# A hybrid decoder layer on eight cores: the per-layer-embedding and final-norm tail of each token group is put into the next group's up-projection loop

## The chip, the cores and the metric

The kernel runs on all 8 NeuronCores of one Trainium2 chip. Every core runs the same program on 2 of the 16 sequences of 2048 tokens; no core talks to another. The metric is the device time of the slowest core, in microseconds (us), lower is better.

## The reference, cut to what matters

Each sequence goes through a mixer (short convolution beside sparse attention), which the change does not touch, and then through this, for h of 2048 x 1024:

```
h = h + mixed @ w_out                                  # 1024 x 1024
u = causal_dwconv(rms_norm(h, g_ffn) @ w_up, w_conv)   # 1024 x 5632, width-3 conv over time
u_gate, u_val = split(u)
h = h + (silu(u_gate) * u_val) @ w_down                # 2816 x 1024
ple_gate = sigmoid(rms_norm(h, g_ple) @ w_ple_gate)    # 1024 x 1024
h = h + ple_gate * (p @ w_ple_proj)                    # p is 2048 x 256
out = rms_norm(h, g_final)
```

Everything after the mixer's `mixed` works token by token, except that the convolution needs the last two tokens before a group.

## The kernel before, in words

For each of its two sequences a core runs `phase1` (mixer; it leaves `mixedT` in SBUF) and `phase2` (the lines above), with a barrier behind each. `phase2` takes the 2048 tokens in four groups (`gi`) of 512 tokens, each of four tiles (`t4`) of 128 tokens on the partitions. A group runs in four stages, in this order of the program:

- **Front.** For each tile: load x into `h[t4]`, 16 matmuls with `w_out` (two halves of 512 columns, 8 chunks each), two adds into `h`, and `rmsnorm_T`: on ScalarE a Square with a sum, a Sqrt, on VectorE a reciprocal, on ScalarE a scaled copy to bf16 (`xs`), 8 transposes on TensorE into the one transpose bank `PB`, and one multiply on VectorE into `nT`.
- **Up loop.** 22 steps `f`. `up_head(f)` loads 2 x 256 KB of `w_up` into one of four buffers `wub`, does 16 matmuls of 128x512 into a pair of PSUM banks (three pairs in turn) and copies them on ScalarE to `abuf`. `up_mid(f-1)` and `up_tail(f-2)`, written behind `up_head(f)`, do the convolution (ScalarE twice, VectorE four times), the Silu and the product, and write `actT`.
- **Down loop.** 2 halves x 22 steps: one load of 128 KB of `w_down` into one of eight buffers `wdb`, 4 matmuls.
- **Tail.** Four tiles of `rmsnorm_T` with the load of p, its copy, 2 transposes and a copy to `ppT`; then 8 pieces (tile, half) of 8+2 matmuls, a Sigmoid, a multiply and an add; then four final norms (Square, Sqrt, reciprocal, one multiply by VectorE into `outt`) and the store of 512 KB each.

No planner orders the work. Each engine runs its instructions strictly in the order in which the program lists them, and each instruction first waits for what it depends on. All loads and stores of these stages are issued by one queue, SyncE's (SP). A transfer waits there for its conditions, with all later ones behind it. Dependencies are by named resource: both loads of one `wub` buffer write the same name (`('wub', k)`), so the second one waits until the first has landed.

Almost all instructions are issued by helpers, so rows show the helpers' lines: L268 is a matmul, L271 a transpose, L274 a ScalarE operation, L277 a two-tensor operation of VectorE, L280 a scalar-tensor-tensor one, L289 a copy, L292 a reciprocal, L298 a DMA. In the rows `pb` are the seven matmul banks, `pbt` is `PB`, and `arena` is all of SBUF.

Of the kernel before, what the change touches and what calls it, by code (L numbers as in the profile page):

```python
# [222 lines left out]
def build_program(debug=None):  # L223
# [458 lines left out]
    def phase2(s):  # L682
        state['off'] = base_off
        h = [carve([128, D], F32) for _ in range(4)]
# [29 lines left out]

        for gi in range(CFG['ng2']):
            g0 = gi * 512
            for t4 in range(4):
                tok = slice(g0 + t4 * 128, g0 + (t4 + 1) * 128)
                dma('sp', h[t4], dr['x'][s, tok, :], r=[], w=[('h', t4)])
                for half in range(2):  # L720
                    pk = ck['pp'] % 4; ck['pp'] += 1
# [4 lines left out]
                    tt('dve', hs, P[pk], hs, ALU.add, r=[('P', pk), ('h', t4)], w=[('h', t4)])
                if t4 >= 1:
                    rmsnorm_T(h[t4 - 1], ('h', t4 - 1), g_ffn, 'g_ffn', slice((t4 - 1) * 128, t4 * 128))
            rmsnorm_T(h[3], ('h', 3), g_ffn, 'g_ffn', slice(3 * 128, 4 * 128))
            def up_head(f):  # L730
                k = ck['u'] % 4; ck['u'] += 1
                dma('sp', wub[k][:, :, 0:128], w_up_v[:, :, f * 128:(f + 1) * 128], r=['w_up_bf'], w=[('wub', k)])
                dma('sp', wub[k][:, :, 128:256], w_up_v[:, :, DFF + f * 128:DFF + (f + 1) * 128], r=['w_up_bf'], w=[('wub', k)])
                pg = (ck['pp'] % 3) * 2; ck['pp'] += 1
                us = []
                for hv in range(2):
                    pk = pg + hv
                    for kc in range(8):
                        mm(P[pk], lhsT=wub[k][:, kc, hv * 128:(hv + 1) * 128], rhs=nT[:, kc, :], start=(kc == 0), stop=(kc == 7),
                           r=[('wub', k), ('nT', 0)], w=[('P', pk)])  # L740
                    a = ck['ab'] % 4; ck['ab'] += 1
                    us.append((a, hv * NF + f, pk))
                for (a, fi, pk) in us:
                    act(abuf[a][:, 2:514], P[pk], AF.Copy, r=[('P', pk)], w=[('abuf', a)])
                    cp('dve', abuf[a][:, 0:2], hal[:, fi, :], r=['hal'], w=[('abuf', a)])
                return us

            def up_mid(us):
                for (a, fi, pk) in us:
                    act(ub[a], abuf[a][:, 0:512], AF.Copy, r=[('abuf', a), 'cwf'], w=[('ub', a)], scale=cwf[:, 0, fi:fi + 1])  # L750
                    cp('dve', hal[:, fi, :], abuf[a][:, 512:514], r=[('abuf', a)], w=['hal'])
                for tap in (1, 2):
                    for (a, fi, pk) in us:
                        stt('dve', ub[a], abuf[a][:, tap:tap + 512], cwf[:, tap, fi:fi + 1], ub[a], ALU.mult, ALU.add,
                            r=[('abuf', a), 'cwf', ('ub', a)], w=[('ub', a)])

            def up_tail(f, us):
                q = ck['sg'] % 2; ck['sg'] += 1
                act(sg[q], ub[us[0][0]], AF.Silu, r=[('ub', us[0][0])], w=[('sg', q)])
                tt('dve', actT[:, f, :], sg[q], ub[us[1][0]], ALU.mult, r=[('sg', q), ('ub', us[1][0])], w=['actT'])  # L760

            hist = {}
            for f in range(NF + 2):
# [4 lines left out]
                if 0 <= f - 2 < NF:  # L768
                    up_tail(f - 2, hist[f - 2])
            for half in range(2):  # L770
                banks = [0, 1, 2, 3] if half == 0 else [4, 5, 6, 0]
# [6 lines left out]
                for t4 in range(4):  # L778
                    hs = h[t4][:, half * 512:(half + 1) * 512]
                    tt('dve', hs, P[banks[t4]], hs, ALU.add, r=[('P', banks[t4]), ('h', t4)], w=[('h', t4)])  # L780
            for t4 in range(4):
                tok = slice(g0 + t4 * 128, g0 + (t4 + 1) * 128)
                rmsnorm_T(h[t4], ('h', t4), g_ple, 'g_ple', slice(t4 * 128, (t4 + 1) * 128))
                kp = t4 % 2
                dma('sp', pt[kp], dr['p'][s, tok, :], r=[], w=[('pt', kp)])
                act(pbf[kp], pt[kp], AF.Copy, r=[('pt', kp)], w=[('pbf', kp)])
                for c in range(2):
                    tr(PBa[:, c * 128:(c + 1) * 128], pbf[kp][:, c * 128:(c + 1) * 128], r=[('pbf', kp)], w=['PB'])
                cp('dve', ppT[:, :, t4 * 128:(t4 + 1) * 128], PBa[:, 0:256].rearrange("p (c t) -> p c t", c=2), r=['PB'], w=['ppT'])
# [60 lines left out]
```

How the kernel before makes its waits and increments, by code:

```python
            def f(eng):  # L128
                waited = {}
                cnt = {}
                for op in sched.eng_list[ename]:
                    need = {}
                    for d in op.deps:
                        k = sched.ops[d].comp
                        need[k[:3]] = max(need.get(k[:3], 0), k[3])
                    if op.dma and op.dk >= NDSEM:
                        key = ('d', ename, op.dk % NDSEM)
                        need[key] = max(need.get(key, 0), 16 * (op.dk // NDSEM))
                    for key, val in need.items():
                        if waited.get(key, 0) >= val:
                            continue
                        waited[key] = val
                        eng.wait_ge(sems[key], val)
                    if op.emit is None:
                        if op.sig:
                            eng.drain().then_inc(sems[op.comp[:3]], 1)
                        continue
                    ins = op.emit(eng)
                    if op.dma:
                        ins.then_inc(sems[op.comp[:3]], 16)
                        cnt[op.dk % NDSEM] = cnt.get(op.dk % NDSEM, 0) + 1
                    elif op.sig:
                        ins.then_inc(sems[op.comp[:3]], 1)
                for i, c in cnt.items():
                    key = ('d', ename, i)
                    if waited.get(key, 0) < 16 * c:
                        eng.wait_ge(sems[key], 16 * c)
```

## Time and profile before

| | |
|---|---|
| median of 2 runs | 4453.1 us (4437.8 and 4468.4) |
| profiled execution, its own time | 4407.9 us |
| its span, slowest core (3) | 4406.4 us; all cores 4373.0 to 4406.4 |
| TensorE busy | 3012.1 us, 68% |
| VectorE, ScalarE busy | 1663.8 us (38%), 1717.0 us (39%) |
| chain that ended last | TensorE 51%, VectorE 13%, ScalarE 12%, DMA 12%, issue 9% |
| phase2 of the first sequence | x loaded at 1318 us, last store at about 2240 us |

The shares are means over stages that differ: the attention part of phase1 has no DMA and a TensorE at half clock, while a group of phase2 takes about 228 us of four unlike stages. The profiled execution lies 45 us (1.0%) below the median of the timed runs. Times are read below from the second and third group's borders of the first sequence on core 3 (1493 to 1728 us).

### The profile page before, as it was taken

The numbers are of one execution on the slowest core, as the hardware profiler recorded it, in microseconds if no ns is written. First come the engines' busy times: TensorE is split into PE (matmuls) and PEld (weight loads), VectorE is DVE, ScalarE is ACT, GpSimd is POOL, SyncE is SP. The second block draws the span as 40 slices with busy tenths as digits, with TensorE's granted clock in tenths as the row PEclk, the third lists the DMA queues.
The fourth block names the chain that finished last, engine by engine and source line by source line (L and its number), as shares of the span: only waits on it lengthen the run. The fifth ranks groups of instructions, "written<-read, shape, count | busy, mean of one in ns | idle before, by whom it ended". The sixth has DMA issues, their size and how long they took to land.

```text
span 4406.4 us, 48183 instructions; the slowest of 8 cores (4373.0 to 4406.4 us)
## 1 busy us (share of the span) xinstructions
PE 3012.1 (68%) x13438; PEld 1211.0 (27%) x13438; DVE 1663.8 (38%) x4046; ACT 1717.0 (39%) x2887; POOL 50.6 (1%) x65
## 2 busy tenths in 40 slices
PE   0774567787767777767737845777778576767686
PEld 0332122222223333323313322222222232333332
DVE  0452322211116464645525523222111173737373
ACT  1531333334425353534444313333343253526252
POOL 0001000000000000000000000000000000000000
PEclk9986555555558888888968955555555698989798
DMA  7756940000024242433336520000000343434342
GB/s 93 130 104 69 109 62 1 1 1 1 1 49 112 71 123 79 108 94 99 102 94 112 115 13 1 1 1 1 1 1 1 89 108 91 100 99 98 93 103 72
DMA packets 738757, 286.28 MB, mean 65 GB/s; under 512 B 665312, under 2 KB 719584, under 8 KB 737824
## 3 DMA queue, kind: packets, MB, share of 16 engines
q1 hardware_dynamic: 690608, 251.09, 23.8%
q0 software_dynamic: 47888, 32.12, 7.4%
q8 instruction: 115, 1.88, 0.2%
q14 instruction: 146, 1.20, 0.1%
HBM read 298.47 MB, written 44.61 MB: 78 GB/s over the span
## 4 chain that ended last, share of the span: by engine, by line
PE 51%; DVE 13%; ACT 12%; DMA 12%; issue 9%; SPq 2%; DVEq 1%; ACTq 0%; POOL 0%; PEldq 0%; POOLq 0%; PEld 0%
PE pb L268 48%; ACT arena L274 9%; DMA arena<-w_up_bf 6%; DVE arena L280 6%; DVE arena L277 4%; PE pbt L271 3%; ACT L274 3%; SPq L298 2%; DVE arena L292 1%; DMA arena<-x 1%; DVE arena L284 1%; DMA arena<-w_in_bf 1%; DMA arena<-w_conv_mix 1%; DMA arena<-w_ffn_conv 1%; DVE arena L289 1%
## 5 line engine op out<-in xcount | busy, mean ns | idle before, releaser
L268 PE MATMUL pb<-arena 128*128 128x512 bf16 (+4 forms) x12414 | 2901.2, 381 | 504.1 <-ACT arena L274 164.7
L268 PEld LDWEIGHTS pb<-arena 128*128 128x128 bf16 (+2 forms) x12414 | 1126.6, 109 | 2249.9 <-issue 1489.7
L274 ACT ACTIVATE arena<-pb 128x512 bf16<-128x512 f32 (+4 forms) x1512 | 857.3, 574 | 1608.7 <-PE pb L268 1398.3
L274 ACT ACTIVATE arena<-arena 128x512 f32<-128x512 f32 (+4 forms) x1072 | 689.9, 687 | 836.3 <-DVE arena L277 575.0
L271 PE MATMUL pbt<-arena 128*128 128x128 bf16 (+1 forms) x1024 | 129.9, 277 | 875.3 <-ACT arena L274 597.4
L280 DVE SCALAR_TENSOR_TENSOR arena<-arena 128x512 f32<-128x512 f32 (+2 forms) x832 | 595.3, 768 | 42.5 <-ACT arena L274 19.7
L277 DVE TENSOR_TENSOR arena<-pb,arena 128x512 f32<-128x512 f32 (+2 forms) x548 | 317.1, 593 | 668.7 <-PE pb L268 379.3
L284 DVE TENSOR_SCALAR arena<-pb 128x4 f32<-128x4 f32 x192 | 31.2, 162 | 1114.6 <-PE pb L268 1114.6
L271 PEld LDWEIGHTS pbt<-arena 128*128 128x128 bf16 (+1 forms) x1024 | 86.5, 121 | 930.1 <-issue 924.7
L277 DVE TENSOR_TENSOR arena<-arena 128x512 bf16<-128x512 f32 (+4 forms) x674 | 295.7, 439 | 46.7 <-DVE arena L277 0.7
L274 ACT ACT_TABLE_LOAD x139 | 178.3, 1283 | 222.1 <-PE pb L268 131.9
L277 DVE TENSOR_TENSOR arena<-pbt,arena 128x1024 bf16<-128x1024 bf16 (+1 forms) x128 | 139.7, 1092 | 250.3 <-PE pbt L271 246.7
L292 DVE RECIPROCAL arena<-arena 128x4 f32<-128x4 f32 (+2 forms) x360 | 86.4, 240 | 345.6 <-ACT arena L274 324.8
L289 DVE COPY arena<-arena 128x2 f32<-128x2 f32 x768 | 128.9, 168 | 165.3 <-ACT arena L274 124.2
L280 DVE SCALAR_TENSOR_TENSOR arena<-pb,arena 128x32 f32<-128x32 f32 x192 | 48.1, 250 | 20.8 <-DVE arena L280 0.7
L295 POOL MEMSET arena<- 128x32 bf16 (+5 forms) x18 | 15.8, 975 | 3106.6 <-DVEq L146 1672.1
L289 DVE COPY arena<-pbt 32x128 bf16<-32x128 bf16 (+1 forms) x96 | 22.9, 239 | 55.9 <-PE pbt L271 55.9
L274 ACT ACTIVATION_READ_ACCUMULATOR arena<-arena 128x1 f32 x160 | 30.2, 189 | 0.0
L284 DVE TENSOR_SCALAR arena<-pb,arena 128x32 f32<-128x32 f32 x64 | 16.1, 251 | 7.0 <-DVE arena L292 0.3
L284 DVE TENSOR_SCALAR arena<-arena 128x32 f32<-128x32 f32 x64 | 15.5, 241 | 7.0 <-DVE arena L616 0.3
L616 DVE MAX8 arena<-arena 128x8 f32<-128x32 f32 x64 | 12.5, 195 | 7.0 <-DVE arena L277 0.5
L286 DVE TENSOR_SCALAR arena<-arena 128x32 bf16<-128x32 f32 x64 | 11.6, 182 | 7.1 <-DVE arena L284 0.5
(16 smaller groups left out, 36.7 us busy)
## 6 DMA issues: line engine op xcount, KB each, us to landing
arena<-w_up_bf SPq DMA_DIRECT2D x352, 256.0 KB, 3.7
arena<-w_down_bf SPq DMA_DIRECT2D x352, 128.0 KB, 2.2
arena<-w_in_bf SPq DMA_DIRECT2D x132, 256.0 KB, 3.6
arena<-x SPq DMA_DIRECT2D x64, 512.0 KB, 5.2
out<-arena SPq DMA_DIRECT2D x32, 512.0 KB, 2.7
w_up_bf<-w_up POOLq DMA_DIRECT2D x2, 5632.0 KB, 66.0
arena<-w_in_bf SPq DMA_DIRECT2D x64, 128.0 KB, 2.9
w_in_bf<-w_in POOLq DMA_DIRECT2D x5, 1136.0 KB, 50.2
```

Of the source, the lines that this page charges most:

```text
L268: S.add('pe', lambda e: e.matmul(o, lhsT=lhsT, rhs=rhs, start=start, stop=stop, **kw), r=r, w=w)
L271: S.add('pe', lambda e: e.transpose(out=o, in_=in_, identity=ident), r=list(r) + ['ident'], w=w)
L274: S.add('act', lambda e: e.activation(out=o, in_=in_, func=func, **kw), r=r, w=w)
L277: S.add(eng, lambda e: e.tensor_tensor(out=o, in0=a, in1=b, op=op), r=r, w=w)
L280: S.add(eng, lambda e: e.scalar_tensor_tensor(out=o, in0=a, scalar=sc, in1=b, op0=op0, op1=op1), r=r, w=w)
L284: S.add(eng, lambda e: e.tensor_scalar(out=o, in0=a, scalar1=s1, scalar2=None, op0=op0), r=r, w=w)
L286: S.add(eng, lambda e: e.tensor_scalar(out=o, in0=a, scalar1=s1, scalar2=s2, op0=op0, op1=op1), r=r, w=w)
L289: S.add(eng, lambda e: e.tensor_copy(out=o, in_=a), r=r, w=w)
L292: S.add('dve', lambda e: e.reciprocal(out=o, in_=a), r=r, w=w)
L295: S.add(eng, lambda e: e.memset(o, v), r=(), w=w)
L298: S.add(eng, lambda e: e.dma_start(out=o, in_=in_, **kw), r=r, w=w, dma=True)
L616: S.add('dve', lambda e: e.max(out=top8, in_=score), r=['score'], w=['top8'])
```

## The change

The tail of a group is no longer run behind its down loop. `tail_stages` cuts it into 16 functions: `s1(t4)` (norm, transposes, p), `s2(t4, half)` (one piece of the gate and projection), `s3(t4)` (final norm and store). They go on a list, `pend2`, and the up loop of the **next** group runs one of them at the end of each of its steps 0 to 15, in the order s1(0), s1(1), s2(0,0), s2(0,1), s1(2), s3(0), s2(1,0), s2(1,1), s1(3), s3(1), s2(2,0), s2(2,1), s3(2), s2(3,0), s2(3,1), s3(3). The last group's list is run in the same order behind its down loop. So that two groups can be alive, there are two sets of four `h` tiles; to pay for them, `wdb` has four buffers in place of eight, and the final norm is written in place instead of to `outt`. The normed tiles of the tail go to the second `nT` buffer, with a name for each tile.

```diff
-        h = [carve([128, D], F32) for _ in range(4)]
+        hsets = [[carve([128, D], F32) for _ in range(4)] for _ in range(2)]
-        wdb = [carve([128, 512], BF16) for _ in range(8)]
+        wdb = [carve([128, 512], BF16) for _ in range(4)]
-        outt = [carve([128, D], F32) for _ in range(2)]
...
+            def s1(t4):
+                def f():
+                    tok = slice(g0 + t4 * 128, g0 + (t4 + 1) * 128)
+                    rmsnorm_T(h[t4], ('h', gi % 2, t4), g_ple, 'g_ple', slice(t4 * 128, (t4 + 1) * 128), nb=1, nres=('nT1', t4))
+                    kp = t4 % 2
+                    dma('sp', pt[kp], dr['p'][s, tok, :], r=[], w=[('pt', kp)])
+                    act(pbf[kp], pt[kp], AF.Copy, r=[('pt', kp)], w=[('pbf', kp)])
+                    for c in range(2):
+                        tr(PBa[:, c * 128:(c + 1) * 128], pbf[kp][:, c * 128:(c + 1) * 128], r=[('pbf', kp)], w=['PB'])
+                    cp('dve', ppT[:, :, t4 * 128:(t4 + 1) * 128], PBa[:, 0:256].rearrange("p (c t) -> p c t", c=2), r=['PB'], w=[('ppT', t4)])
...
+            def s3(t4):
+                def f():
...
+                    act(junk, h[t4], AF.Square, r=[hr], w=['junk', ('ss', k)], scale=1.0 / 32, accum_out=ss[k])
+                    act(rr[k], ss[k], AF.Sqrt, r=[('ss', k)], w=[('rr', k)], bias=EPS, scale=1.0)
+                    recip(rr[k], rr[k], r=[('rr', k)], w=[('rr', k)])
+                    stt('dve', h[t4], h[t4], rr[k], gfin, ALU.mult, ALU.mult, r=[hr, ('rr', k), 'gfin'], w=[hr])
+                    dma('sp', out[s, tok, :], h[t4], r=[hr], w=[])
...
+            return [s1(0), s1(1), s2(0, 0), s2(0, 1), s1(2), s3(0), s2(1, 0), s2(1, 1), s1(3), s3(1),
+                    s2(2, 0), s2(2, 1), s3(2), s2(3, 0), s2(3, 1), s3(3)]
...
             for f in range(NF + 2):
...
                     up_tail(f - 2, hist[f - 2])
+                pop2()
+            while pend2:
+                pop2()
...
-                    k = ck['d'] % 8; ck['d'] += 1
+                    k = ck['d'] % 4; ck['d'] += 1
...
+            pend2.extend(tail_stages(gi, h))
+        while pend2:
+            pop2()
```

The first place is the SP queue at a border between two groups and in the up loop behind it. Ahead of the change it holds, behind the down loop's loads:

```order
L298 DMA arena<-w_down_bf 128x512 x44
L298 DMA arena<-p 128x256 x4
L298 DMA out<-arena 128x1024 x4
L298 DMA arena<-x 128x1024 x4
L298 DMA arena<-w_up_bf 128x8x128 x44
```

With the change the same stretch, up to step 9 of the loop, reads:

```order
L298 DMA arena<-x 128x1024 x4
L298 DMA arena<-w_up_bf 128x8x128 x2
L298 DMA arena<-p 128x256
L298 DMA arena<-w_up_bf 128x8x128 x2
L298 DMA arena<-p 128x256
L298 DMA arena<-w_up_bf 128x8x128 x6
L298 DMA arena<-p 128x256
L298 DMA arena<-w_up_bf 128x8x128 x2
L298 DMA out<-arena 128x1024
L298 DMA arena<-w_up_bf 128x8x128 x6
L298 DMA arena<-p 128x256
L298 DMA arena<-w_up_bf 128x8x128 x2
```

The x loads of the next group have moved ahead of the stores, and each store now stands between the `w_up` loads of its own step and those of the next one. The second place is one such store with what each transfer waits for (`d_sp_N`: an earlier transfer of this queue, `s_pe_0`, `s_dve_0`, `s_act_0`: TensorE, VectorE, ScalarE), in the kernel with the change:

```order
L298 DMA arena<-p 128x256 [waits d_sp_1,s_act_0,d_sp_11]
L298 DMA arena<-w_up_bf 128x8x128 [waits d_sp_3,s_pe_0,d_sp_12]
L298 DMA arena<-w_up_bf 128x8x128 [waits d_sp_12,d_sp_13]
L298 DMA out<-arena 128x1024 [waits s_dve_0,d_sp_14]
L298 DMA arena<-w_up_bf 128x8x128 [waits d_sp_6,s_pe_0]
L298 DMA arena<-w_up_bf 128x8x128 [waits d_sp_15]
```

The store of tile 0 waits for VectorE; the two loads of step 6 stand behind it, and the second of them waits for the first. The third place is TensorE in the same loop. Each removed row is one stage of the group before, 40 transposes in one block; the new rows have ten transposes behind the 16 matmuls of each of the steps 0, 1, 4 and 8:

```order
-L268 MATMUL pb<-arena 128x512 x528
-L271 MATMUL pbt<-arena 128x128 x40
-L268 MATMUL pb<-arena 128x512 x112
+L268 MATMUL pb<-arena 128x512 x16
+L271 MATMUL pbt<-arena 128x128 x10
+L268 MATMUL pb<-arena 128x512 x16
+L271 MATMUL pbt<-arena 128x128 x10
+L268 MATMUL pb<-arena 128x512 x68
+L271 MATMUL pbt<-arena 128x128 x10
+L268 MATMUL pb<-arena 128x512 x84
+L271 MATMUL pbt<-arena 128x128 x10
+L268 MATMUL pb<-arena 128x512 x456
```

The transposes that stood in one block between the down loop and the gate's matmuls now stand between the matmuls of neighbouring steps of the up loop; the number of matmuls is the same.

## Rows read from the trace of the kernel before

**Rows 1.** Busy time by stage: tail, front, up loop, down loop.
```profile
core 3: us, PE busy (x) PEld busy (x) DVE busy (x) ACT busy (x) POOL busy (x), PEclk, DMA share, GB/s
1499.90:1549.90 50.00, 31.45 (x153) 14.85 (x152) 23.75 (x40) 24.52 (x43) 0.00 (x0) 0.80 0.07 27
1549.90:1583.20 33.30, 12.55 (x64) 6.36 (x65) 11.95 (x17) 9.69 (x16) 0.00 (x0) 0.69 0.56 158
1583.20:1687.80 104.60, 80.09 (x352) 33.82 (x353) 85.25 (x198) 66.26 (x111) 0.00 (x0) 0.94 0.45 101
1687.80:1728.30 40.50, 40.47 (x176) 17.73 (x176) 2.99 (x5) 0.00 (x0) 0.00 (x0) 0.94 0.43 124
```
**Rows 2.** Chain of waits at the border of two groups: start, length, what.
```profile
1551.69 4.83 DMA arena<-x
...
1556.62 0.70 DVE arena L277
```
**Rows 3.** Timeline of the tail: start, length, engine, what, [idle before, releaser].
```profile
1500.24 1.06 ACT L274 ACTIVATE arena<-arena 128x1024 bf16<-128x1024 f32 x1 [42.20 <-DVE arena L277]
...
1501.47 1.28 ACT L274 ACT_TABLE_LOAD   x1
1502.76 0.21 ACT L274 ACTIVATE arena<-arena 128x1 f32<-128x1 f32 x1
...
1504.62 0.88 PE L271 MATMUL pbt<-arena 128*128 128x128 bf16 x8 [4.69 <-ACT arena L274]
...
1507.09 0.37 PE L271 MATMUL pbt<-arena 128*128 128x128 bf16 x2 [1.58 <-DVE arena L277]
...
1521.78 19.16 PE L268 MATMUL pb<-arena 128*128 128x512 bf16 x80
...
1526.77 0.60 ACT L274 ACTIVATE arena<-pb 128x512 f32<-128x512 f32 x1
1527.47 0.69 DVE L277 TENSOR_TENSOR arena<-pb,arena 128x512 f32<-128x512 f32 x1 [5.09 <-ACT arena L274]
...
1541.10 1.05 ACT L274 ACTIVATE arena<-arena 128x1024 bf16<-128x1024 f32 x1
...
1544.18 1.28 DVE L280 SCALAR_TENSOR_TENSOR arena<-arena 128x1024 f32<-128x1024 f32 x1
...
1545.55 5.99 SPq L298 DMA_DIRECT2D out<-arena  x4
```
**Rows 4.** Timeline of one step of an up loop, same columns.
```profile
1427.79 1.26 ACT L274 ACTIVATE arena<-pb 128x512 f32<-128x512 f32 x2 [1.29 <-DVE arena L280]
1428.17 0.68 DVE L277 TENSOR_TENSOR arena<-arena 128x512 bf16<-128x512 f32 x1
...
1428.23 3.61 PE L268 MATMUL pb<-arena 128*128 128x512 bf16 x16 [0.78 <-DMA arena<-w_up_bf]
...
1428.95 1.84 ACT L274 ACTIVATE arena<-arena 128x512 f32<-128x512 f32 x3
...
1429.80 2.74 DVE L280 SCALAR_TENSOR_TENSOR arena<-arena 128x512 f32<-128x512 f32 x4
1432.08 1.26 ACT L274 ACTIVATE arena<-pb 128x512 f32<-128x512 f32 x2 [1.29 <-DVE arena L280]
```
**Rows 5.** The w_up loads of the up loop: starts, and time to landing.
```profile
L298 SPq DMA_DIRECT2D arena<-w_up_bf x36: 359/360/1164, 1588.7 to 1669.4; - x36
...
DMA to landing us min/median/max: 3.1/3.6/4.7
```
**Rows 6.** What SP waited for in 1588 to 1670: us in total, times, longest.
```profile
SPq L143 <- DMA arena<-w_up_bf: 61.4, 18, 4.3
```
**Rows 7.** Timeline of TensorE, end of the up loop.
```profile
1673.10 3.61 PE L268 MATMUL pb<-arena 128*128 128x512 bf16 x16 [0.86 <-DMA arena<-w_up_bf]
1687.80 12.41 PE L268 MATMUL pb<-arena 128*128 128x512 bf16 x46 [11.09 <-DVE arena L277]
```
**Rows 8.** Busy time in two stretches behind idle time of TensorE, columns as Rows 1.
```profile
1505.00:1525.40 20.40, 8.44 (x46) 4.53 (x45) 6.27 (x11) 7.88 (x15) 0.00 (x0) 0.50 0.05 14
1583.20:1586.80 3.60, 3.59 (x9) 1.33 (x10) 0.00 (x0) 0.00 (x0) 0.00 (x0) 0.51 0.00 0
```
**Rows 9.** The w_down loads of the down loop: time to landing.
```profile
DMA to landing us min/median/max: 1.9/2.2/3.7
```

More of the change, by code:

```diff
@@ L713, in phase2, with up_head @@
         ck = {'u': 0, 'd': 0, 'pp': 0, 'ab': 0, 'o': 0, 'sg': 0}
+        def up_head(f):
+            k = ck['u'] % 4; ck['u'] += 1
+            dma('sp', wub[k][:, :, 0:128], w_up_v[:, :, f * 128:(f + 1) * 128], r=['w_up_bf'], w=[('wub', k)])
+            dma('sp', wub[k][:, :, 128:256], w_up_v[:, :, DFF + f * 128:DFF + (f + 1) * 128], r=['w_up_bf'], w=[('wub', k)])
+            pg = (ck['pp'] % 3) * 2; ck['pp'] += 1
+            us = []
+            for hv in range(2):
+                pk = pg + hv
+                for kc in range(8):
+                    mm(P[pk], lhsT=wub[k][:, kc, hv * 128:(hv + 1) * 128], rhs=nT[:, kc, :], start=(kc == 0), stop=(kc == 7),
+                       r=[('wub', k), ('nT', 0)], w=[('P', pk)])
+                a = ck['ab'] % 4; ck['ab'] += 1
+                us.append((a, hv * NF + f, pk))
+            for (a, fi, pk) in us:
+                act(abuf[a][:, 2:514], P[pk], AF.Copy, r=[('P', pk)], w=[('abuf', a)])
+                cp('dve', abuf[a][:, 0:2], hal[:, fi, :], r=['hal'], w=[('abuf', a)])
+            return us
@@ new lines, in up_mid @@
+        def up_mid(us):
+            for (a, fi, pk) in us:
+                act(ub[a], abuf[a][:, 0:512], AF.Copy, r=[('abuf', a), 'cwf'], w=[('ub', a)], scale=cwf[:, 0, fi:fi + 1])
+                cp('dve', hal[:, fi, :], abuf[a][:, 512:514], r=[('abuf', a)], w=['hal'])
+            for tap in (1, 2):
+                for (a, fi, pk) in us:
+                    stt('dve', ub[a], abuf[a][:, tap:tap + 512], cwf[:, tap, fi:fi + 1], ub[a], ALU.mult, ALU.add,
+                        r=[('abuf', a), 'cwf', ('ub', a)], w=[('ub', a)])
@@ L725, in phase2 @@
                     hs = h[t4][:, half * 512:(half + 1) * 512]
-                    tt('dve', hs, P[pk], hs, ALU.add, r=[('P', pk), ('h', t4)], w=[('h', t4)])
+                    tt('dve', hs, P[pk], hs, ALU.add, r=[('P', pk), hr], w=[hr])
                 if t4 >= 1:
[L728 to L760, printed above, removed]
+                    rmsnorm_T(h[t4 - 1], ('h', gi % 2, t4 - 1), g_ffn, 'g_ffn', slice((t4 - 1) * 128, t4 * 128))
+            rmsnorm_T(h[3], ('h', gi % 2, 3), g_ffn, 'g_ffn', slice(3 * 128, 4 * 128))
             hist = {}
@@ L779, in phase2 @@
                     hs = h[t4][:, half * 512:(half + 1) * 512]
[L780 to L789, printed above, removed]
@@ L804, in phase2 @@
-            for t4 in range(4):
-                tok = slice(g0 + t4 * 128, g0 + (t4 + 1) * 128)
-                k = cnt['n'] % 2; cnt['n'] += 1
-                o = ck['o'] % 2; ck['o'] += 1
-                act(junk, h[t4], AF.Square, r=[('h', t4)], w=['junk', ('ss', k)], scale=1.0 / 32, accum_out=ss[k])
-                act(rr[k], ss[k], AF.Sqrt, r=[('ss', k)], w=[('rr', k)], bias=EPS, scale=1.0)
-                recip(rr[k], rr[k], r=[('rr', k)], w=[('rr', k)])
-                stt('dve', outt[o], h[t4], rr[k], gfin, ALU.mult, ALU.mult, r=[('h', t4), ('rr', k), 'gfin'], w=[('outt', o)])
-                dma('sp', out[s, tok, :], outt[o], r=[('outt', o)], w=[])
+                    tt('dve', hs, P[banks[t4]], hs, ALU.add, r=[('P', banks[t4]), ('h', gi % 2, t4)], w=[('h', gi % 2, t4)])
```

52 lines of the change are left out of this document (35 added, 17 removed).

## The prediction

> **What bounds the kernel now.** I read the busy time by stage first. Of the 228 us of a group, the tail takes 50, the front 33, the up loop 104.6 and the down loop 40.5 [rows 1]. In the down loop TensorE is busy throughout; in the tail it is busy for 31 of 50 us, so up to 19 us are idle there, and the front has 21 more. The chain of waits shows that the front's first add waits for x, which SP could issue only behind the last store; it starts at 1556.6, 56.7 us behind the end of the down loop [rows 2].
>
> The question is what the up loop has to spare. One step takes 4.29 us from ScalarE's copies to the next copies; VectorE's four operations (2.74) and its product (0.68) plus small copies fill it, and TensorE needs only 3.61 [rows 4]. But there is a second bound, just as near. Of the 36 loads of `w_up` from 1588.7 to 1669.4, SP waited 18 times, 61.4 us in all, for a load to land [rows 5, 6]: the second half of a buffer waits for the first. That makes (80.7 - 3.9) / 17 = 4.5 us per step, and TensorE's last 16 matmuls start when the last load lands [rows 7]. So loads come just in time, and from the first load to its matmuls two landings in a row must pass, about 8 us (0.4 issue + 3.7 + 0.1 + 3.7, from the median of 3.6).
>
> **What goes.** The tail leaves the path, and x is loaded during the down loop. In place of 1556.6 the adds can begin about 2.5 us behind the down loop, when VectorE's four last adds are done and the first `w_out` product exists: 54 us. The front's matmuls lose the cover they had, but now find a TensorE at full clock: 52 to 58 in all, I take **55 us** a group.
>
> **What the up loop gets.** The work alone is little (rival 1). What counts is order. Each engine takes the program's order, so TensorE reaches the transposes of step f behind the matmuls of step f, and goes on to step f+1 only behind them; their input is made by ScalarE and VectorE at the end of their own step f. I count from the end of TensorE's 16 matmuls of a step to the start of the next ones.
>
> - *s1* (steps 0, 1, 4, 8). From the Square to the transposes took 4.4 us with a table load, and from there to the end of the second transposes 2.8 [rows 3]: 7.2, or 5.9 where the Sqrt table is still loaded. Ahead of the Square stand the last copy (0.7) and ScalarE's three operations (1.84) [rows 4]. Step 0: 0.7 + 5.9 = 6.6. Step 1: 0.7 + 1.2 + 5.9 + 0.8 (the reciprocal waits behind VectorE's four) = 8.6. Steps 4 and 8: 0.7 + 1.8 + 7.2 = 9.7.
> - *s3* (5, 9, 12, 15). ScalarE: 0.7 + 1.8, a table load of 1.28 to come back to Silu, then from Square to the store's issue 4.45 (1541.10 to 1545.55) [rows 3]: 8.2. The loads of step f+1 stand in SP behind this store, so none of them is issued earlier, and 8.0 us pass until they have landed: gap 16.2. In steps 12 and 15 the load for Silu may be unneeded (Sigmoid ran last, no row shows whether the two share a table): 15.5.
> - *s2* (eight steps). 10 matmuls of 0.226 = 2.3 us each; the step is then TensorE's, 5.9 us, as VectorE has 4.3 + 1.4.
> - *Restart.* Behind the tail's idle time the granted clock was 0.50 (1.2 GHz), and at the up loop's start 0.51, with 9 matmuls in 3.6 us [rows 8]. So the 16 matmuls behind a long gap take 3.6 + 7 x 0.226 = 5.2 us, not 3.6.
>
> The loop, added up: step 0, 5.2 + 6.6 = 11.8; step 1, 5.2 + 8.6 = 13.8; steps 2 and 3, 5.2 + 3.6 + 4.6 = 13.4; step 4, 3.6 + 9.7 = 13.3; step 5, 5.2 + 16.2 = 21.4; 6 and 7, 13.4; 8, 13.3; 9, 21.4; 10 and 11, 13.4; 12, 3.6 + 15.5 = 19.1; 13 and 14, 13.4; 15, 19.1; then five more loads of 4.5, the last 3.6 and the 11.1 us until the down loop [rows 7], 37.2. Sum **224 us** against 104.6: 119.4 more, and 64.4 net of the 55. There are 3 such borders in each of two sequences: 6 x 64.4 = 386 us.
>
> A rule speaks on the table loads. Rows 3 show 1.28 us for one, and the Sqrt starts 0.01 us behind it. The Trainium skill (ScalarE: Activation LUTs, What ACT_TABLE_LOAD costs) gives about 2.66 us for a switch, a drain of 1.38 included, and asks to batch functions by set, which this order undoes; the trace does not show that drain. By the page the sum would be some 100 us higher (below).
>
> **Smaller terms.** The last group's tail, twice, runs behind its down loop in the new order: 9 table loads where there were 3, 6 x 1.28 = 7.7, partly under matmuls, and two more places where transposes wait behind Sigmoids. Bounds 0 and 13, I take 7, so 14. `wdb` with 4 buffers: a load is issued when the matmuls four steps back are done and needed three steps of 0.92 us = 2.8 later [rows 1]; it lands in 2.2, at most 3.7 [rows 9]. The median fits, so only late ones show: 0 to 4 us a down loop, I take 1, so 8 for eight. The p loads and double `h` set cost nothing: their buffers were freed steps or a group before; if not, a p load holds SP for one landing. Sum 386 + 14 + 8 = **+408 us**.
>
> The profiled execution took 4407.9, so the profiled one of the changed kernel would take 4816. The timed median lies 45 above; I predict **4861 us**.
>
> **Rivals.**
> 1. *Faster: the tail hides.* If TensorE keeps a lead over ScalarE (three PSUM pairs would allow two steps) and its transposes find their input ready, a group pays only VectorE's added work, 4 x 1.6 (the wait of 1.58 for it ahead of the second transposes) + 8 x 1.4 (two of 0.69) + 4 x 1.3 = 23 us [rows 3], and gains 55: 6 x -32 + 22 = -170, 4283 us. It decides as soon as all added gaps stay under 55 us a group. For it: TensorE idles only 0.8 us a step at full lead. Against: TensorE cannot pass a transpose in order, and the p and store transfers share SP with `w_up`. 5%.
> 2. *Same: SP is no bound.* If the weights of the steps behind a store are in SBUF already, each of the four s3 gaps shrinks from about 16 to 2 us, 57 less: 64.4 - 57 = 8 a group, 6 x 8 + 22 = +70, 4523 us. Against: the queue's order shows the loads behind the store. 7%.
> 3. *Every table switch costs a drain as well.* Ten switches a group lie on the path above; at 1.38 us more each 6 x 14, and 17 in the two last tails: 4962 us. The rule is the page's of above; rows 3 speak against it. 4%.
> 4. My forecast, 84%.
>
> **Range.** Low end of the forecast, a group: landings of 3.1 in the eight pairs of loads -5, and -2 in the last steps; restarts at full clock -11; tables -1; saving 58, -3: -22, six times -132; no smaller terms, -22; runs at the profiled level, -45: 4662. High end: landings of 4.7, +13; saving 52, +3; a table load in each s2 step and in 12 and 15, +4; half clock for half of the gate's matmuls, +10: +30, six times +180, small terms +30: 5071. These do not all meet; I take **4660 to 5030**, which leaves out rivals 1 and 2 and the far edge, about 2 in 10. A measurement here tells 2% (89 us) from no change. Faster 0.05, same 0.07, slower 0.88.
>
> **What would show it.** Up loop of the second to fourth group near 224 us, that of the first unchanged near 105. SP waiting for VectorE four times a loop, each followed by TensorE waiting for `w_up`, 14 to 17 us idle. Ten transposes with 6 to 10 us of idle TensorE ahead. Mean granted clock of that loop under 0.8 instead of 0.94. From the down loop's end to the first up matmul about 28 us instead of 83. The first thing to fail would be the s3 gap: if TensorE finds the weights of steps 6, 10, 13 and 16 waiting, I am wrong by some 340 us.

## The result: 11% slower

| | before | changed |
|---|---|---|
| median of all timed runs | 4443.6 us (10 runs) | 4926.4 us (11 runs) |
| ratio | | 1.1126, 95% interval 1.1067 to 1.1185 |
| profiled execution, span of the slowest core | 4406.4 us | 4906.4 us |
| mean granted clock of that core | 0.714 | 0.692 |
| ScalarE table loads | 139 | 307 |

The prediction was 4861 us, 4660 to 5030, slower with a chance of 0.88. The ratio leaves out executions in which one die was disturbed by a lower clock; the medians hold them.

Where the 500 us of span went is read from TensorE's order of work, which is the same in every execution: the start of the first matmul of each stage. Means per stage of the slowest core, in us:

| stage | how many | before | changed | difference in all |
|---|---|---|---|---|
| from the down loop's end to the next up loop (before: tail and front) | 6 | 84.0 | 30.5 | -320 |
| up loop with deferred work | 6 | 106.2 | 233.0 | +761 |
| up loop of the first group | 2 | 104.9 | 104.5 | -1 |
| down loop | 8 | 40.2 | 44.1 | +31 |
| tail of the last group, to TensorE's last matmul | 2 | 40.9 | 51.2 | +21 |

The sum is +491 of the 500. The rest lies outside these stages: 19 us more ahead of `phase2`, in a part that the change does not touch (the first load of `w_out` is issued at 1305.4 us instead of 1286.2, at a mean granted clock of 0.60 instead of 0.63 until then), and 9 less in the fronts of the two first groups. The change does what it says, the border of two groups shrinks by 53.5 us, and the loop that takes the work in grows by 127.

The busy time by stage of the changed kernel shows how (an up loop with deferred work, and the down loop behind it; columns as in [rows 1]).

```profile
1548.40:1781.84 233.44, 119.83 (x473) 49.75 (x473) 108.42 (x234) 122.38 (x179) 0.00 (x0) 0.75 0.23 53
1781.84:1826.47 44.63, 41.92 (x176) 17.03 (x176) 2.95 (x5) 0.00 (x0) 0.00 (x0) 0.94 0.46 131
```

Against the third line of [rows 1], VectorE has 23 us more and ScalarE 56 us more, but neither is busy for much over half of the 233 us, nor is TensorE. No engine is full: the loop waits. The timeline of TensorE in this loop has all of it (start, length, what, idle time before and who ended it):

```profile
1548.40 5.21 PE L268 MATMUL pb<-arena 128*128 128x512 bf16 x16 [1.65 <-DVE arena L277]
1557.29 0.61 PE L271 MATMUL pbt<-arena 128*128 128x128 bf16 x8 [3.67 <-ACT arena L274]
1559.37 0.37 PE L271 MATMUL pbt<-arena 128*128 128x128 bf16 x2 [1.48 <-DVE arena L277]
1559.54 6.48 PE L268 MATMUL pb<-arena 128*128 128x512 bf16 x16
1571.66 1.01 PE L271 MATMUL pbt<-arena 128*128 128x128 bf16 x8 [5.64 <-ACT arena L274]
1574.15 0.37 PE L271 MATMUL pbt<-arena 128*128 128x128 bf16 x2 [1.48 <-DVE arena L277]
1574.31 17.15 PE L268 MATMUL pb<-arena 128*128 128x512 bf16 x68
1600.45 1.01 PE L271 MATMUL pbt<-arena 128*128 128x128 bf16 x8 [8.98 <-ACT arena L274]
1603.04 0.37 PE L271 MATMUL pbt<-arena 128*128 128x128 bf16 x2 [1.58 <-DVE arena L277]
1603.21 5.14 PE L268 MATMUL pb<-arena 128*128 128x512 bf16 x16
1624.25 17.75 PE L268 MATMUL pb<-arena 128*128 128x512 bf16 x68 [15.90 <-DMA arena<-w_up_bf]
...
1676.33 17.32 PE L268 MATMUL pb<-arena 128*128 128x512 bf16 x68 [17.11 <-DMA arena<-w_up_bf]
1710.64 17.23 PE L268 MATMUL pb<-arena 128*128 128x512 bf16 x68 [17.00 <-DMA arena<-w_up_bf]
1744.72 12.94 PE L268 MATMUL pb<-arena 128*128 128x512 bf16 x48 [16.86 <-DMA arena<-w_up_bf]
```

The 16 matmuls of steps 0 and 1 are each followed by a wait for ScalarE, ten transposes, and only then the next 16; the same comes in steps 4 and 8. Behind steps 5, 9, 12 and 15, which end in a store, TensorE waits 16 to 17 us for `w_up`, 66.9 us in all.

The chain of waits through the first of these four, in the changed kernel, shows the order in which it is made up:

```profile
1611.57 1.68 ACT arena L274 x3
...
1613.32 1.28 ACT L274
...
1615.18 1.30 DVE arena L280
...
1616.60 0.35 SPq L298
...
1617.10 3.79 DMA arena<-w_up_bf
...
1620.95 3.16 DMA arena<-w_up_bf
...
1624.25 6.09 PE pb L268 x14
```

Silu and Square on ScalarE, the table load for Sqrt, VectorE's final multiply, the store's issue on SP, and then the two `w_up` loads of the next step one behind the other, 7.0 us. In the same loop SP waited as follows:

```profile
SPq L143 <- DVE arena L280: 121.0, 4, 46.8
SPq L143 <- DMA arena<-w_up_bf: 59.7, 18, 3.9
```

Four waits for VectorE, one for each store. In those 121 us SP issued nothing, although for some 110 of them the buffer of the next `w_up` loads was free: only in the first 10 us of the first wait was TensorE still at the step that had used it last.

### The profile page after: what moved, and what is told of

Same layout as the page of the kernel before. It is cut to its first block, busy times and chain, and to the rows that moved or that the text cites. A ratio compares the mean times of both kernels' runs of the same rounds, so it can differ in the third digit from the quotient of the medians.

```text
span 4906.4 us, 47931 instructions; the slowest of 8 cores (4854.3 to 4906.4 us)
## 1 busy us (share of the span) xinstructions
PE 3127.0 (64%) x13438; PEld 1230.8 (25%) x13438; DVE 1664.4 (34%) x4046; ACT 1929.2 (39%) x3055; POOL 50.5 (1%) x65
## 4 chain that ended last, share of the span: by engine, by line
PE 51%; ACT 16%; DMA 12%; DVE 11%; issue 8%; SPq 2%; DVEq 1%; ACTq 0%; POOL 0%; PEldq 0%; POOLq 0%; PEld 0%
PE pb L268 49%; ACT arena L274 11%; DMA arena<-w_up_bf 6%; ACT L274 5%; DVE arena L280 4%; DVE arena L277 3%; PE pbt L271 2%; SPq L298 2%; DMA arena<-w_down_bf 2%; DVE arena L292 1%; DVE arena L284 1%; DMA arena<-w_conv_mix 1%; DMA arena<-w_ffn_conv 1%; DMA arena<-w_in_bf 1%; DVEq L143 1%
## 5 line engine op out<-in xcount | busy, mean ns | idle before, releaser
L268 PE MATMUL pb<-arena 128*128 128x512 bf16 (+4 forms) x12414 | 3024.4, 393 | 841.1 <-DMA arena<-w_up_bf 431.3
L268 PEld LDWEIGHTS pb<-arena 128*128 128x128 bf16 (+2 forms) x12414 | 1149.9, 111 | 2676.5 <-issue 2054.7
L274 ACT ACTIVATE arena<-pb 128x512 bf16<-128x512 f32 (+4 forms) x1512 | 846.2, 573 | 1946.6 <-PE pb L268 1866.0
L284 DVE TENSOR_SCALAR arena<-pb 128x4 f32<-128x4 f32 x192 | 31.1, 162 | 1112.9 <-PE pb L268 1112.9
L277 DVE TENSOR_TENSOR arena<-arena 128x512 bf16<-128x512 f32 (+4 forms) x674 | 295.2, 438 | 48.4 <-DVE arena L277 2.5
```

Of the source, the lines that this page charges most:

```text
L268: S.add('pe', lambda e: e.matmul(o, lhsT=lhsT, rhs=rhs, start=start, stop=stop, **kw), r=r, w=w)
L274: S.add('act', lambda e: e.activation(out=o, in_=in_, func=func, **kw), r=r, w=w)
L277: S.add(eng, lambda e: e.tensor_tensor(out=o, in0=a, in1=b, op=op), r=r, w=w)
L284: S.add(eng, lambda e: e.tensor_scalar(out=o, in0=a, scalar1=s1, scalar2=None, op0=op0), r=r, w=w)
```

## The experiments

The table has all kernels but two, whose text says why; the loop is the one with deferred work, mean of six; spans are those of the profiled executions. The kernels with one edit, apart from the halves in the kernel before, were run once or twice, so they are judged by their stages, which repeat well: the six loops took 230.8 to 233.7 us in the changed kernel and 170.7 to 172.4 with the stores moved.

| kernel | span | loop | border | down | last tails |
|---|---|---|---|---|---|
| before | 4406 | 106.2 | 84.0 | 40.2 | 40.9 |
| changed | 4906 | 233.0 | 30.5 | 44.1 | 51.2 |
| stores from GpSimd's queue | 4535 | 171.9 | 30.5 | 44.2 | 50.6 |
| halves of `w_up` named apart | 4817 | 219.1 | 30.8 | 44.6 | 50.9 |
| s1 a step ahead | 4730 | 207.8 | 30.3 | 43.6 | 50.5 |
| these three together | 4404 | 148.9 | 30.1 | 45.6 | 49.9 |
| grouped by table | 4369 | 151.9 | 30.3 | 41.0 | 38.5 |
| one user of the bank a step | 4294 | 138.9 | 30.5 | 40.2 | 41.0 |
| transposes ahead of the convolution | 4249 | 130.3 | 30.9 | 40.7 | 40.8 |
| changed, six `w_down` buffers | 4892 | 232.4 | 31.1 | 42.2 | 52.3 |
| before, four `w_down` buffers | 4429 | 105.3 | 85.3 | 42.1 | 41.8 |

The theory was that of the prediction: in the loop each engine and SP waits in program order for work of its own step. The rivals: that ScalarE's and VectorE's added work is on the path in any case, and that each table switch costs a drain.

### The store behind which the weights wait

```diff
-                    dma('sp', out[s, tok, :], h[t4], r=[hr], w=[])
+                    dma('pool', out[s, tok, :], h[t4], r=[hr], w=[])
```

> The changed kernel with one edit: the four stores of a group are issued from GpSimd's queue, not from SP's. Theory (a store that waits for VectorE holds the w_up loads behind it in SP): the four idle times of TensorE of 15.9 to 17.1 us behind steps 5, 9, 12 and 15 shrink to about 3 us each, since the weights of the next steps are already in SBUF; the up loop with deferred work falls from 233 to about 178 us, the whole from 4908 to about 4578 (4540 to 4650). Rival A (the chain Square, Sqrt, final multiply on ScalarE and VectorE sets the gap, not the loads): the loop stays above 225 us and the whole above 4860. Rival B (the final norm is no matter, the transposes are): the same, above 4860.

One queue name in one line takes 61.1 us off each loop and 371 us off the span; the expected 178 and 4578 were 6 and 41 us too high. TensorE's timeline in the same place, with the stores on GpSimd's queue:

```profile
1594.50 16.06 PE L268 MATMUL pb<-arena 128*128 128x512 bf16 x68
1612.09 3.61 PE L268 MATMUL pb<-arena 128*128 128x512 bf16 x16 [1.54 <-ACT arena L274]
1626.28 1.01 PE L271 MATMUL pbt<-arena 128*128 128x128 bf16 x8 [10.58 <-ACT arena L274]
...
1711.79 0.59 PE L268 MATMUL pb<-arena 128*128 128x512 bf16 x1 [18.80 <-DVE arena L277]
```

Steps 5 to 7 now run in one piece of 68 matmuls; of the four waits for `w_up` none is left. Some of it turned into others: TensorE gets ahead of ScalarE, so the wait ahead of step 8's transposes is 10.6 instead of 9.0, and the one ahead of the down loop 18.8 instead of 10.5. What came back is therefore 61.1 us and not all 66.9. A loop of 172 us rules out both rivals of this experiment, which wanted one above 225.

### The two landings in a row

```diff
-            dma('sp', wub[k][:, :, 0:128], w_up_v[:, :, f * 128:(f + 1) * 128], r=['w_up_bf'], w=[('wub', k)])
-            dma('sp', wub[k][:, :, 128:256], w_up_v[:, :, DFF + f * 128:DFF + (f + 1) * 128], r=['w_up_bf'], w=[('wub', k)])
+            dma('sp', wub[k][:, :, 0:128], w_up_v[:, :, f * 128:(f + 1) * 128], r=['w_up_bf'], w=[('wub', k, 0)])
+            dma('sp', wub[k][:, :, 128:256], w_up_v[:, :, DFF + f * 128:DFF + (f + 1) * 128], r=['w_up_bf'], w=[('wub', k, 1)])
...
-                       r=[('wub', k), ('nT', 0)], w=[('P', pk)])
+                       r=[('wub', k, hv), ('nT', 0)], w=[('P', pk)])
```

> The changed kernel with one edit: the two halves of a w_up buffer have names of their own, so the second load no longer waits until the first has landed. Theory (behind a store two landings in a row pass before the next matmuls): each of the four gaps behind a store loses 3 to 4 us, 16.7 to about 13, the loop falls from 233 to about 217, and the first group's loop, which has no deferred work, from 105 to about 100 (VectorE's 4.29 us a step instead of SP's 4.5). Whole: 4908 - 6 x 16 - 2 x 5 = about 4800. Rival A (loads are not what the gap waits for): no gap changes, 4890 to 4920. Rival B (two loads at once share the same DMA bandwidth and land as late as two in a row): the same as rival A.

The stores are on SP again here. The four gaps, in TensorE's timeline:

```profile
1610.85 17.51 PE L268 MATMUL pb<-arena 128*128 128x512 bf16 x68 [12.94 <-DMA arena<-w_up_bf]
...
1658.67 17.49 PE L268 MATMUL pb<-arena 128*128 128x512 bf16 x68 [13.22 <-DMA arena<-w_up_bf]
...
1690.11 17.14 PE L268 MATMUL pb<-arena 128*128 128x512 bf16 x68 [13.94 <-DMA arena<-w_up_bf]
1721.09 23.05 PE L268 MATMUL pb<-arena 128*128 128x512 bf16 x96 [13.85 <-DMA arena<-w_up_bf]
```

Each lost 3.0 to 3.9 us, one landing less, as expected; the span of 4817 against the expected 4800. The second half of the theory was wrong: the first group's loop stayed at 104.6, not 100. So I ran that edit on the kernel before.

> The kernel before with one edit: the two halves of a w_up buffer have names of their own. In the changed kernel this edit left the first group's up loop, which holds no deferred work, at 104.6 us. Theory A (of the prediction: SP's chain of landings, 4.5 us a step, is the loop's second bound): loops of 105 to 106 us shorten to about 100 to 101, span -30 to -40, 4370. Theory B (VectorE's 4.29 us a step with the start and the end, 22 x 4.29 + 10.5 = 104.9, is the bound, and SP only keeps up with it): loops stay at 104.5, only the two slow ones (110.9, 106.4) fall, span -5 to -15, about 4395.

The ratio to the kernel before is 1.0018 (0.9968 to 1.0068), which leaves no room for the 30 to 40 us of theory A. In the profiled execution the second to fourth groups' loops took 104.3 to 107.5 us. One of 106.5 had a mean granted clock of 0.77 and TensorE busy for 94.7 us of it, against 0.94 and 80.1 in [rows 1]; as the whole execution was granted less (0.675 on this core, 0.714 in the kernel before), its span is not set beside the others. Theory B holds: 22 steps of VectorE's 4.29 us and 10.5 us at start and end make 104.9, SP's chain of landings only keeps pace with it, and taking it away brings nothing.

### Transposes whose input is made in the same step

s1 is cut at its operations; `s1a` is the part on ScalarE with the load of p, `s1b` the eight transposes and their product, `s1c` the two of p.

```diff
-            return [s1(0), s1(1), s2(0, 0), s2(0, 1), s1(2), s3(0), s2(1, 0), s2(1, 1), s1(3), s3(1),
-                    s2(2, 0), s2(2, 1), s3(2), s2(3, 0), s2(3, 1), s3(3)]
+            return [s1a(0), seq(s1b(0), s1a(1)), seq(s1c(0), s1b(1)), seq(s1c(1), s2(0, 0)), seq(s2(0, 1), s1a(2)), seq(s1b(2), s3(0)),
+                    seq(s1c(2), s2(1, 0)), seq(s2(1, 1), s1a(3)), seq(s1b(3), s3(1)), seq(s1c(3), s2(2, 0)),
+                    s2(2, 1), s3(2), s2(3, 0), s2(3, 1), s3(3)]
```

> The changed kernel with s1 cut in three: its ScalarE part (Square, Sqrt, scaled copy, p) stands one step of the up loop ahead of its eight transposes, and these one step ahead of p's two transposes. Theory (TensorE waits in order for transposes whose input is made in the same step): the four gaps in steps 0, 1, 4 and 8 (5.9, 8.3, 11.7 and 11.7 us, 37.6 in all) shrink to 1 to 3 us each, but ScalarE then sets those steps (about 9 us of work in an s1 step against 6 of TensorE), so 20 to 28 us a loop are won: 233 to about 209, the whole from 4908 to about 4765. Rival A (ScalarE and VectorE had all this work on the path anyway): less than 8 us a loop, above 4860. Rival B (all 37 us come back): below 4700.

25.2 us a loop, as expected (20 to 28), and a span of 4730 where about 4765 was expected. TensorE's timeline still has waits at the transposes, but for other reasons:

```profile
1536.49 0.61 PE L271 MATMUL pbt<-arena 128*128 128x128 bf16 x8 [0.22 <-ACT arena L274]
...
1549.37 1.01 PE L271 MATMUL pbt<-arena 128*128 128x128 bf16 x8 [6.71 <-DVE arena L289]
...
1570.77 1.01 PE L271 MATMUL pbt<-arena 128*128 128x128 bf16 x8 [4.41 <-ACT arena L274]
```

The first wait is gone. The second is for VectorE's copy out of the one transpose bank, since p's transposes and the next tile's now stand in one step. With 0.2, 8.5 (1.8 and 6.7), 4.4 and 4.7 us at the four tiles the waits are not all down to the 1 to 3 us each that I expected. Of the 177 us less of span the six loops make 151; 27 lie ahead of `phase2`, in a part that this edit does not touch.

### What a table switch costs

```diff
-                    act(sgm[q], P[pk], AF.Sigmoid, r=[('P', pk)], w=[('sgm', q)])
+                    act(sgm[q], P[pk], AF.Silu, r=[('P', pk)], w=[('sgm', q)])
```

> The changed kernel with Silu in place of Sigmoid in the gate of the deferred tail, so the gate's values are others; nothing else differs. Theory (Sigmoid and Silu do not share a table, a switch costs 1.28 us and nothing more): table loads fall from 307 to about 190; the gaps ahead of the next matmuls in steps 4 and 8 fall from 11.7 to about 10.4, those in steps 12 and 15 by 1.3; a loop falls by 5 to 8 us, the whole from 4908 to about 4855. Rival A (a switch costs about 2.7 us with a drain, as the Trainium skill has it in ScalarE: Activation LUTs, What ACT_TABLE_LOAD costs): 10 to 16 us a loop, about 4815. Rival B (table loads lie beside TensorE's work): within 10 us of 4908.

This trace lacks some per cent of the matmul records, so it is not in the table. The loop read from its timeline is 222.0 us (1537.70 to 1759.71), 11.4 less than the changed kernel's in the same place; the span is 4817, 89 less. But 17 of the 89 us lie ahead of `phase2` (its first load is issued at 1288.3 instead of 1305.4 us), where the edit changes nothing. The loop and the span are Rival A's figures and not the ones I gave. But the rows do not show its mechanism. ScalarE's timeline in a gate step of the changed kernel:

```profile
1582.17 1.28 ACT L274 ACT_TABLE_LOAD   x1
1583.47 0.63 ACT L274 ACTIVATE arena<-arena 128x512 f32<-128x512 f32 x1
1584.11 1.28 ACT L274 ACT_TABLE_LOAD   x1
1585.41 1.58 ACT L274 ACTIVATE arena<-pb 128x512 f32<-128x512 f32 x3
...
1590.16 1.28 ACT L274 ACT_TABLE_LOAD   x1
```

A load, Silu, a load, Sigmoid: each function starts 0.01 to 0.02 us behind its load, and the second load 0.01 us behind Silu, so a switch costs ScalarE 1.28 us. Table loads fell by 96, to 211 where I expected about 190: 16 in each of the six loops (29 to 13), that is 20.5 us of ScalarE a loop, of which 11.4 came back. With a drain of 1.38 more each, 42.6 us of ScalarE a loop would have gone. Loop and rows together say that the switch costs 1.28 us and that somewhat over half of that was on the path, more than the 5 to 8 us a loop that I gave: in a gate step ScalarE has no pause, 6.05 us pass from one load for Sigmoid to the next (1584.11 to 1590.16), against TensorE's 5.9, so it does not catch up, and it enters steps 4 and 8 about 0.9 us late. The waits ahead of the transposes of steps 4 and 8 shrank from 9.0 to 6.8, those behind steps 12 and 15 from 17.0 and 16.9 to:

```profile
1690.99 16.25 PE L268 MATMUL pb<-arena 128*128 128x512 bf16 x67 [14.50 <-DMA arena<-w_up_bf]
1722.13 1.87 PE L268 MATMUL pb<-arena 128*128 128x512 bf16 x4 [14.89 <-DMA arena<-w_up_bf]
```

More than one load each: the debt of the gate steps before is in them.

### The down loop and its buffers

The first of two kernels is the kernel before with four `w_down` buffers, the other is the changed one with six.

```diff
-        wdb = [carve([128, 512], BF16) for _ in range(8)]
+        wdb = [carve([128, 512], BF16) for _ in range(4)]
...
-                    k = ck['d'] % 8; ck['d'] += 1
+                    k = ck['d'] % 4; ck['d'] += 1
```

> The kernel before with one edit: four buffers for w_down in place of eight. Theory (with four buffers a load that lands late is not covered; the down loop of the changed kernel took 44.1 us against 40.2): all eight down loops take 43.5 to 45 us, all other stages are as before, the span is 25 to 40 us above that of the kernel before (4406 in its profiled run). Rival (the down loop of the changed kernel is longer for another reason: the lower granted clock, or the x and w_up loads that now run beside it): down loops stay at 40 to 41 us, span within 10 us.

Down loops of 40.9 to 43.8, mean 42.1, and a span 22 us longer: less than the 43.5 to 45 and the 25 to 40 expected, and half of what the changed kernel shows.

```diff
-        wdb = [carve([128, 512], BF16) for _ in range(4)]
+        wdb = [carve([128, 512], BF16) for _ in range(6)]
...
-                    k = ck['d'] % 4; ck['d'] += 1
+                    k = ck['d'] % 6; ck['d'] += 1
```

> The changed kernel with one edit: six buffers for w_down instead of four. In the kernel before, four buffers cost 1.9 us a down loop (40.2 to 42.1); the changed kernel's down loops take 3.9 more. Theory (late loads expose themselves with four buffers, more often when x and w_up loads run beside them at the end): down loops fall from 44.1 to about 41, all else stays, span 4906 - 8 x 3 = about 4882. Rival (something else in the changed kernel, such as the granted clock at the loop's start, makes them longer): down loops stay above 43, span within 10 us of 4906.

Six of the eight down loops took 40.5 to 40.8 us, as expected; the other two, of the second sequence, 48.4 and 45.9, with TensorE busy without a pause at a mean granted clock of 0.78 and 0.82 instead of 0.93. So no down loop waited for its weights any more, though the mean is 42.2 and the span 14 us lower, not 24. With six buffers the three later kernels have 41.0, 40.2 and 40.7. So buffers explain the term; four cost 1.9 us in the old neighbourhood and 3.9 in the new one. That the rest comes from x and `w_up` being loaded beside it fits the order of the queue, but no run took those loads away alone.

### The edits together, and a version that wins

> The changed kernel with three edits together: stores from GpSimd's queue, halves of w_up with names of their own, s1's ScalarE part a step ahead of its transposes. Theory (TensorE's waits are gone, ScalarE is what is left: 22 x 3.7 us plus 63 us of deferred work with its table loads is 144, plus start and end 10): loop 150 to 160 us (233 changed, 172 with the stores moved alone), border 30, down 44, tails of the last groups 51: 4420 to 4480, within 2% of the kernel before. Rival A (the single gains add up: -61, -14, -24 a loop): loop 134, about 4320. Rival B (the gaps of s1 come back elsewhere): loop above 165, about 4500.

The kernel has the three edits above together. The loop is 148.9, below the expected 150 to 160, and the timed ratio to the kernel before is 1.0013 (0.9977 to 1.0049): the slowdown is gone, nothing is won. The single gains, 61 + 14 + 25 = 100, would have made 133. No run shows by itself what keeps the other 16 us. ScalarE's total, which I had expected to be the bound, is busy for 118.5 us of one loop of 148.3, and the wait of 6.7 us for the transpose bank is there as in the kernel with s1 ahead.

The next kernel keeps the three edits, with six `w_down` buffers, and orders the deferred work by table. `sA` is the Squares, `sR` the Sqrts and reciprocals, `sX` the scaled copy and p, `sB` and `sC` the transposes of the tile and of p, `sF` the last multiply and the store.

```diff
+            return [seq(sA(0, 1), sR(0, 1)), seq(sX(0), sA(2, 3), sR(2, 3)), seq(sB(0), sX(1)), seq(sC(0), sB(1), sX(2)), seq(sC(1), sB(2), sX(3)),
+                    seq(sC(2), sB(3), s2(0, 0)), seq(sC(3), s2(0, 1)), s2(1, 0), seq(s2(1, 1), sA(0)), seq(s2(2, 0), sA(1)), s2(2, 1),
+                    seq(s2(3, 0), sA(2)), s2(3, 1), seq(sA(3), sR(0, 1, 2, 3)), sF(0), sF(1), sF(2), sF(3)]
```

> As b1_three, but with the deferred work cut and ordered by table: the Squares and Sqrts of all four tiles of the first norm in steps 0 and 1, where the Sqrt table is still loaded, their scaled copies, transposes and p each in a step of its own, the eight gate pieces in steps 5 to 12, the Squares of the final norm beside them, all its Sqrts in step 13 and its multiplies and stores in 14 to 17; six w_down buffers, which SBUF has room for. Theory (ScalarE bounds the loop: deferred work is now 4 x 2.8 + 8 x 3.2 + 8.4 = 45 us on it): loop 135 to 145 us, border 30, down 40, against 106, 84 and 40 before: 6 x (140 + 30.5 - 190) = -117, +10 in the last tails, 4300, 2 to 3% faster than before. Rival A (VectorE and TensorE wait for one another in the gate steps, 8 us each): loop above 160, no gain over the kernel before. Rival B (the table loads lie beside other work): no better than b1_three by more than 20 us.

Not as expected: the loop is 151.9, no better than the 148.9 before. The span fell by 35 us only through the down loops, which have six buffers, and the last tails, which have 3 table loads each instead of 9. Table loads did fall, from 295 to 235, and ScalarE is busy for 107.7 us of a loop of 154.3, 11 less than before, so its total was not what set the loop. The timeline says what took their place:

```profile
1561.59 0.28 DVE L289 COPY arena<-pbt 128x256 bf16<-128x256 bf16 x1
1562.02 1.01 PE L271 MATMUL pbt<-arena 128*128 128x128 bf16 x8 [4.43 <-DVE arena L289]
```

There is one transpose bank. p's transposes fill it, VectorE's copy out of it stands at the end of its step, behind the convolution, and the next tile's transposes wait for it with all later matmuls behind them. So the next kernel puts only one user of the bank into a step:

```diff
-            return [seq(sA(0, 1), sR(0, 1)), seq(sX(0), sA(2, 3), sR(2, 3)), seq(sB(0), sX(1)), seq(sC(0), sB(1), sX(2)), seq(sC(1), sB(2), sX(3)),
-                    seq(sC(2), sB(3), s2(0, 0)), seq(sC(3), s2(0, 1)), s2(1, 0), seq(s2(1, 1), sA(0)), seq(s2(2, 0), sA(1)), s2(2, 1),
+            return [seq(sA(0, 1), sR(0, 1)), seq(sX(0), sA(2, 3), sR(2, 3)), seq(sB(0), sX(1)), sC(0), seq(sB(1), sX(2)),
+                    seq(sC(1), s2(0, 0)), seq(sB(2), sX(3)), seq(sC(2), s2(0, 1)), seq(sB(3), s2(1, 0)), seq(sC(3), s2(1, 1), sA(0)),
+                    seq(s2(2, 0), sA(1)), s2(2, 1),
```

> b2_grouped with one user of the transpose bank per step: the eight transposes of a tile and p's two never in the same step. There TensorE waited about 5 us in each of steps 2 to 5 for the bank, whose copy stands at the end of VectorE's step, so the loop took 151.9 us. Theory (that wait is what kept it above the 135 to 145 expected): 4 waits of 5 us fall to 1 or 2 us each, loop 137 to 142, whole 60 to 90 us below b2_grouped's 4369 span, 4290, 2 to 3% faster than before. Rival (ScalarE's total, about 127 us with start and end, and its table loads set the loop whatever the order): loop 148 to 152, whole within 25 us of b2_grouped.

The loop is 138.9, span 4294, ratio to before 0.9737 (0.9668 to 0.9806), so 1.9 to 3.3% faster. The last kernel runs `sB` and `sC` directly behind the 16 matmuls of their step, so that VectorE empties the bank before its convolution:

```diff
                 if f < NF:
                     hist[f] = up_head(f)
+                post = None
+                if pend2:
+                    pre, post = pend2.pop(0)
+                    pre()
...
-                pop2()
+                if post:
+                    post()
```

> As b3_spread, but the transposes and their copy on VectorE stand ahead of the convolution of their step (directly behind its 16 matmuls), so the bank is free again before VectorE's 2.74 us of the step. Theory (TensorE's wait for the bank is VectorE's place in the order): no wait of TensorE for VectorE's copy above 1 us, loop 3 to 8 us below b3_spread's. Rival (VectorE waits for the transposes with the whole convolution behind it, which gives back what TensorE gains): loop equal to b3_spread's within 2 us or longer.

The loop is 130.3, 8.6 less, span 4249, ratio to before **0.9651 (0.954 to 0.9763)**. The waits for the bank are now 0.8 to 1.5 us, so the expected bound of 1 us held for some of them and not for all. The busy time of its loop, and TensorE's row behind it:

```profile
1533.45:1664.41 130.96, 99.31 (x472) 44.09 (x473) 106.39 (x234) 107.30 (x169) 2.18 (x4) 0.92 0.40 97
```
```profile
1551.03 0.27 PE L271 MATMUL pbt<-arena 128*128 128x128 bf16 x2 [1.44 <-DVE arena L289]
...
1555.57 0.61 PE L271 MATMUL pbt<-arena 128*128 128x128 bf16 x8 [0.80 <-DVE arena L289]
...
1664.41 1.87 PE L268 MATMUL pb<-arena 128*128 128x512 bf16 x4 [20.47 <-DVE arena L277]
```

VectorE has almost the same work as in the changed kernel (106 and 108 us), and ScalarE 15 us less. What separates 233 from 130 us is otherwise only where the same work stands in the queues and, for the halves, what a load waits for. The clock follows: 0.92 instead of 0.75.

## Why the prediction was right, point by point

**The bound.** The first group's loop took 104.5 us (near 105 was forecast) and the border 30.5 (about 28). Of the two bounds named for a step only VectorE's is one; SP's chain of landings keeps pace with it. This did no harm, as the 8 us from a store to the next weights was used from the same reading, and measured 7.5 (1616.60 to 1624.12).

**What goes.** 53.5 us for the 55 predicted.

**What the loop gets.** Gaps from the end of 16 matmuls to the start of the next, changed kernel, first loop:

| behind step | predicted | measured |
|---|---|---|
| 0 | 6.6 | 5.9 |
| 1 | 8.6 | 8.3 |
| 4, 8 | 9.7 | 11.7 |
| 5 | 16.2 | 15.9 |
| 9 | 16.2 | 17.1 |
| 12, 15 | 15.5 | 17.0 |

The gaps add up to 104.6 us for 98.0; with the rest the loop is 233.0 for 224. The mechanism was right at each of the eight places, and the edits of the stores, the halves and s1 show three of its links. The idle time ahead of the transposes was 3.7, 5.6, 9.0 and 9.0 us, the first two below the 6 to 10 named as a sign. The term mis-sized is the tables: the sum gave half a load to steps 12 and 15 and none to come back to Silu to 4 and 8. The rows show Silu and Sigmoid under different tables, so steps 4 and 8 have a whole load more and 12 and 15 another half, and ScalarE also brings some 0.9 us of delay from the gate steps with it. That is 1.5 to 2 us in four gaps, 7 us a loop, 42 in all.

**Restarts.** 16 matmuls behind a long gap took 5.1 to 6.5 us for the 5.2 counted. In the loop the mean granted clock was 0.75: TensorE's 432 wide matmuls took 115.5 us, 267 ns each, against 80.1 / 352 = 228 before; at the lower clock TensorE is busy about 17 us a loop longer, of which the sum's eight restarts of 1.6 us held 13. It goes with the gaps: the clock is 0.83 with the stores moved, 0.87 with the three edits and 0.92 in the last kernel.

**Smaller terms.** A down loop cost 3.9 us for the predicted 1 (bounds 0 to 4); the last tails 10.3 each for 7. The sum was +408 and the span moved by +500: 6 x 7.4 for the loop, 9 for the border, 23 for the down loops, 7 for the tails make 83 of the 92 missing. The other 9 lie outside these stages. On the timed median I was off by 65 us and not by 92, and that is luck: I had added the 45 us by which the median lay above the profiled execution before, and for the changed kernel they were 18.

**Rivals.** Rival 1 (the tail hides) and rival 2 (weights there already) needed what the queue's order excluded; the stores' edit shows what rival 2 was worth, 61 us a loop where I had given it 57. Rival 3 (a drain at each switch) would have put the time at 4962, 36 us from the median, nearer than my 4861 (at the level of the profiled execution 4917 against 4908). It is still wrong as a mechanism, by the rows of the table experiment: the Trainium skill's 2.66 us a switch (ScalarE: Activation LUTs, What ACT_TABLE_LOAD costs) does not agree with the 1.28 of this trace. The Trainium skill's advice to batch functions by set (same page, Table sets: the hidden batching unit) agrees with the 11.4 us a loop that 16 switches fewer gave. Grouping alone made no loop shorter (151.9 us for 148.9); it was part of the kernel that won, and no run shows its share there.

**What stays open.** What makes the down loop with four buffers slower beside the new neighbours than alone, 2 us a loop; what keeps 16 us of the single gains when the three edits stand together; and why the changed kernel's `phase1` was granted less clock in the profiled execution, 19 us of its span.

## What to carry to other kernels

Work that is woven into a loop costs what its waits cost in the order of every in-order queue that it touches, not its busy time. For each moved instruction ask who makes its input and in which step, and what stands behind it, above all on the queue that feeds the loop: a store that waits for the loop's own end must not stand ahead of the next loads. Give producers and consumers a step of distance and a shared bank one user per step. Fewer switches of ScalarE's tables help where ScalarE sets the step, as in the gate steps here; grouping alone did not. With all of this the same idea that cost 11% gave 3.5%.
